# Rotary scores of the sample attention as three products of rounded parts

### Which function is being tuned?

```python
past_ckv = cache_ckv[l][page_table].reshape(bs, n_pages * PAGE_SIZE, MLA_KV_LORA)
past_kr = cache_krope[l][page_table].reshape(bs, n_pages * PAGE_SIZE, MLA_ROPE)
...
s = (jnp.einsum('bqhl,bsl->bhqs', ql, ckv) + jnp.einsum('bqhr,bsr->bhqs', qr, kr)).astype(jnp.float32) * scale
s = jnp.where((k_pos[None, :] <= qp[:, None])[None, None], s, -jnp.inf)
p = jax.nn.softmax(s, axis=-1).astype(ckv.dtype)
return jnp.einsum('bqhs,bsl->bqhl', p, ckv)
```

### Which lines change?

The rotary keys of a step are no longer copied once by VectorE. ScalarE writes them rounded (`R4H`, type fp32r), right after the last of its key groups; VectorE subtracts the rounded copy from the same PSUM bank and writes the rest (`R4L`), after `accumulate(s - 1)` and before its copy of the probabilities. The rotary query blocks are split in the same way once a layer (`QRH`, `QRL`). In `scores` the fp32 product gives way to three fp32r products, hi by hi, lo by hi and hi by lo, for both halves. TensorE waits for the semaphore of the rest before the scores, and before it writes again into the PSUM bank of the rotary keys. The space for the new tiles comes from the page slots, five in place of six.

```diff
--- before.py
+++ after.py
@@ -1258,6 +1258,7 @@
 
         o = r1
         QLAT = at("q_latT", o, [P, SB, H, ST]); o += up(TS * H * 4)
+        o_qrb = o
         QRB = at("q_rope_blocks", o, [P, SB, 2, H, ST]); o += up(SB * 2 * 64 * 4)
         CKS = at("ckv_sample", o, [TS, P]); o += up(512)
         WUV = at("w_uv", o, [P, H * VD]); o += up(H * VD * 4)
@@ -1662,14 +1663,16 @@
 
 
         o = o_keep
-        NSL = 6
+        NSL = 5
         PW = KT_N * L // NCH
         TN = KT_N // NCH
         NS = SB * NCH
         PG = at("pages", o, [P, NSL, PW]); o += up(NSL * PW * 4)
         PK = at("pages_kr", o, [P, 2, KT_N * ROPE]); o += up(2 * KT_N * ROPE * 4)
         K4 = at("keysT", o, [P, 2, TN, P]); o += up(2 * TN * P * 4)
-        R4 = at("keys_krT", o, [P, 2, 4 * P]); o += up(2 * 4 * P * 4)
+        R4H, R4L = at("keys_krT_hi", o, [P, 2, 4 * P]), at("keys_krT_lo", o + 8 * P * 4, [P, 2, 4 * P]); o += up(4 * 4 * P * 4)
+        QRL = at("q_rope_lo", o_qrb, [P, SB, 2, H, ST])
+        QRH = at("q_rope_hi", o, [P, SB, 2, H, ST]); o += up(SB * 2 * 64 * 4)
         o_pd = o
         PD = at("dec_probs", o, [P, 2, 2, 4 * P]); o += up(2 * 8 * P * 4)
         PDT = at("dec_probsT", o, [P, 2, 2, 4, P]); o += up(2 * 8 * P * 4)
@@ -1704,14 +1707,17 @@
 
                 return PG[:, s % NSL, t * L:t * L + L]
 
-            KG, A_GROUPS, D_GROUPS = 5, (0, 1, 3), (2, 4)
+            KG, A_GROUPS, D_GROUP = 5, (0, 1, 3), 2
+            s_rh, s_rl, s_qh, s_ql = (sem(x) for x in ("krT_rounded", "krT_rest", "q_rope_rounded", "q_rope_rest"))
 
             def kept(n):
 
                 s, i = divmod(n, KG)
                 if i in A_GROUPS:
                     return s_ka, 3 * s + A_GROUPS.index(i) + 1
-                return s_kd, 2 * s + D_GROUPS.index(i) + 1
+                if i == KG - 1:
+                    return s_rl, s + 1
+                return s_kd, s + 1
 
             with nc.Block() as block:
                 @block.gpsimd
@@ -1758,13 +1764,15 @@
                     def scores(s):
                         b = s // NCH
                         pe.wait_ge(s_ka, 3 * (s + 1))
-                        pe.wait_ge(s_kd, 2 * (s + 1))
+                        pe.wait_ge(s_kd, s + 1)
+                        pe.wait_ge(s_rl, s + 1)
                         if s:
                             pe.wait_ge(s_ex, s)
-                        for y in range(2):
-                            r = slice(64 * y, 64 * y + 64)
-                            pe.matmul(bank(3 + y), QRB[r, b].rearrange("p f h t -> p (f h t)"), R4[r, s % 2, :],
-                                      start=True, stop=True)
+                        for i, (q, k) in enumerate(((QRH, R4H), (QRL, R4H), (QRH, R4L))):
+                            for y in range(2):
+                                r = slice(64 * y, 64 * y + 64)
+                                pe.matmul(bank(3 + y), q[r, b].rearrange("p f h t -> p (f h t)").bitcast(F32R),
+                                          k[r, s % 2, :].bitcast(F32R), start=(i == 0), stop=(i == 2))
                         k4 = K4[:, s % 2].rearrange("p (i f) k -> p i f k", f=4)
                         for y in range(2):
                             for f in range(2):
@@ -1806,6 +1814,7 @@
                     ins.then_inc(s_nv, 1)
                     keys(0)
                     pe.wait_ge(s_na, 1)
+                    pe.wait_ge(s_ql, 1)
                     for s in range(NS):
                         scores(s)
                         if s + 1 < NS:
@@ -1841,8 +1850,7 @@
                     if s >= 2:
                         eng.wait_ge(s_s, s - 1)
                     src = bank(n % 3)
-                    dst = K4[:, s % 2, 4 * i:4 * i + 4].rearrange("p t k -> p (t k)") if i < 4 else R4[:, s % 2, :]
-                    copy(dst, src).then_inc(done, 1)
+                    copy(K4[:, s % 2, 4 * i:4 * i + 4].rearrange("p t k -> p (t k)"), src).then_inc(done, 1)
 
                 def probs_turned(eng, copy, s, y, done):
                     eng.wait_ge(s_t, 2 * s + y + 1)
@@ -1852,10 +1860,18 @@
 
                 @block.scalar
                 def _(act):
+                    def rope_rounded(s):
+                        n = KG * s + KG - 1
+                        act.wait_ge(s_k, n + 1)
+                        if s >= 2:
+                            act.wait_ge(s_s, s - 1)
+                        act.copy(R4H[:, s % 2, :].bitcast(F32R), bank(n % 3)).then_inc(s_rh, 1)
                     act.wait_ge(s_nx, 1)
                     act.activation(SN2, SN2, ACT.Exp).then_inc(s_ne, 1)
+                    act.copy(QRH.bitcast(F32R), QRB).then_inc(s_qh, 1)
                     for i in A_GROUPS:
                         key_group(act, act.copy, 0, i, s_ka)
+                    rope_rounded(0)
                     for s in range(NS):
                         b, c = divmod(s, NCH)
                         if s + 1 < NS:
@@ -1870,6 +1886,7 @@
                                        bias=NMR[:, b, c + 1:c + 2], accum_out=LSP[:, s:s + 1]).then_inc(s_ex, 1)
                         if s + 1 < NS:
                             key_group(act, act.copy, s + 1, A_GROUPS[2], s_ka)
+                            rope_rounded(s + 1)
                         probs_turned(act, act.copy, s, 1, s_pa)
                     act.wait_ge(s_fp, 2)
                     act.activation(FND[:, 0, :], bank(1)[:, 0:SB], ACT.Exp).then_inc(s_fw, 1)
@@ -1910,15 +1927,24 @@
                                                  bank(7)[:, (s % 2) * L:(s % 2) * L + L], ALU.mult, ALU.add).then_inc(s_acc, 1)
                         dve.wait_ge(s_acc, s + 1)
 
-                    for i in D_GROUPS:
-                        key_group(dve, dve.tensor_copy, 0, i, s_kd)
+                    def rope_rest(s):
+                        dve.wait_ge(s_rh, s + 1)
+                        if s >= 2:
+                            dve.wait_ge(s_s, s - 1)
+                        dve.tensor_tensor(R4L[:, s % 2, :].bitcast(F32R), bank((KG * s + KG - 1) % 3), R4H[:, s % 2, :],
+                                          ALU.subtract).then_inc(s_rl, 1)
+                    key_group(dve, dve.tensor_copy, 0, D_GROUP, s_kd)
+                    rope_rest(0)
+                    dve.wait_ge(s_qh, 1)
+                    dve.tensor_tensor(QRL.bitcast(F32R), QRB, QRH, ALU.subtract).then_inc(s_ql, 1)
                     for s in range(NS):
                         maximum(s)
                         if s + 1 < NS:
-                            for i in D_GROUPS:
-                                key_group(dve, dve.tensor_copy, s + 1, i, s_kd)
+                            key_group(dve, dve.tensor_copy, s + 1, D_GROUP, s_kd)
                         if s:
                             accumulate(s - 1)
+                        if s + 1 < NS:
+                            rope_rest(s + 1)
                         probs_turned(dve, dve.tensor_copy, s, 0, s_pd)
                     accumulate(NS - 1)
                     dve.wait_ge(s_fp, 1)
```

### What does the profiler show before the change?

How to read it: one execution, slowest core, us unless ns; L and a number is a source line. 1 busy time by engine, 2 the same in 40 slices (tenths; PEclk the granted TensorE clock), 3 DMA queues, 4 the chain that set the end, 5 groups by cost and what they waited for, 6 DMA issues and landing times. The chain is left out here.

```text
span 3621.5 us, 54209 instructions
## 1 busy us (share of the span) xinstructions
PE 3392.2 (94%) x22788; PEld 2927.1 (81%) x22788; DVE 1468.0 (41%) x2880; ACT 1179.2 (33%) x2238; POOL 194.2 (5%) x252
## 2 busy tenths in 40 slices
PE   6987998998999999999989879999989999999997
PEld 5864556666999999999979445666679999999997
DVE  5136665445432223232532466644444232222324
ACT  5235554444241121212331545634424211111124
POOL 0011211110000000000000121011100000000000
PEclk9998999998999999999989879999989999999998
DMA  5144003442011111111011620044310111111111
GB/s 209 32 145 152 26 1 118 163 162 70 18 36 41 47 44 50 39 50 43 23 52 30 229 87 1 1 175 164 129 47 18 53 42 47 40 48 42 50 49 50
DMA packets 93750, 255.59 MB, mean 71 GB/s; under 512 B 11547, under 2 KB 45629, under 8 KB 82630
## 3 DMA queue, kind: packets, MB, share of 16 engines
q1 hardware_dynamic: 81990, 168.24, 14.2%
q0 software_dynamic: 11520, 83.89, 6.5%
HBM read 245.59 MB, written 6.51 MB: 70 GB/s over the span
## 5 line engine op out<-in xcount | busy, mean ns | idle before, releaser
L398 PE MATMUL psum<-h_hi,w_ffn_hi 128*128 128x384 f32 (+1 forms) x2112 | 696.6, 330 | 0.4 <-DVE h_lo L2203 0.4
L400 PE MATMUL psum<-h_hi,w_ffn_lo 128*128 128x384 f32 (+1 forms) x2112 | 693.3, 328 | 0.0
L399 PE MATMUL psum<-h_lo,w_ffn_hi 128*128 128x384 f32 (+1 forms) x2112 | 683.5, 324 | 0.0
L398 PEld LDWEIGHTS psum<-h_hi,w_ffn_hi 128*128 128x128 f32 x2112 | 396.4, 188 | 1.6 <-issue 1.0
L399 PEld LDWEIGHTS psum<-h_lo,w_ffn_hi 128*128 128x128 f32 x2112 | 396.4, 188 | 0.0
L400 PEld LDWEIGHTS psum<-h_hi,w_ffn_lo 128*128 128x128 f32 x2112 | 395.6, 187 | 0.0
L398 PE MATMUL psum<-ffn_act_hi,w_ffn_hi 128*128 128x384 f32 (+1 forms) x906 | 295.9, 327 | 0.0
L400 PE MATMUL psum<-ffn_act_hi,w_ffn_lo 128*128 128x384 f32 (+1 forms) x906 | 295.7, 326 | 0.0
L384 DVE SCALAR_TENSOR_TENSOR xT<-psum,adaT,xT 128x384 f32<-128x384 f32 (+1 forms) x240 | 136.3, 573 | 392.7 <-PE psum L400 392.7
L399 PE MATMUL psum<-ffn_act_lo,w_ffn_hi 128*128 128x384 f32 (+1 forms) x906 | 295.4, 326 | 0.0
L2219 DVE TENSOR_TENSOR ffn_act<-silu_tmp,psum 128x384 f32<-128x384 f32 x132 | 70.3, 533 | 543.4 <-PE psum L400 543.4
(11 more groups left out here) (388 smaller groups left out, 5948.6 us busy)
## 6 DMA issues: line engine op xcount, KB each, us to landing
w_ada_pair<-in_w_ada SPq DMA_DIRECT2D x48, 1024.0 KB, 5.1
w_ffn<-in_w_gu SPq DMA_DIRECT2D x88, 512.0 KB, 3.4
w_ffn<-in_w_down SPq DMA_DIRECT2D x32, 384.0 KB, 3.1
w_ada_first<-in_w_ada SPq DMA_DIRECT2D x4, 2048.0 KB, 21.1
w_out<-in_w_out SPq DMA_DIRECT2D x16, 512.0 KB, 7.3
w_ffn<-in_w_down SPq DMA_DIRECT2D x22, 320.0 KB, 2.9
w_in_T<-in_w_in_T SPq DMA_DIRECT2D x12, 512.0 KB, 4.5
z<-in_x_prompt SPq DMA_DIRECT2D x8, 512.0 KB, 6.5
```

The costliest lines, as they stand in the source:

```text
L398: pe.matmul(o, wh, xh, start=first, stop=False)
L399: pe.matmul(o, wh, xl, start=False, stop=False)
L400: return pe.matmul(o, wl, xh, start=False, stop=last)
```

### How fast was the old version?

| what | value |
|---|---|
| time, median of 3 runs (lowest to highest) | 3633.04 us (3632.13 to 3633.92) |
| profiled execution: its span | 3621.5 us |
| TensorE matmul busy | 3392.2 us, 94% |
| TensorE weight load busy | 2927.1 us, 81% |
| VectorE busy | 1468.0 us, 41% |
| ScalarE busy | 1179.2 us, 33% |
| TensorE matmul busy in 680 to 720 us (inside the stage of the first layer) | 40.00 of 40.00 us, granted clock 1.00 |
| VectorE and ScalarE busy in the same stretch | 18.85 and 15.88 us |
| DMA in the same stretch | 159 GB/s, 45% of the DMA engines' time |

### What did the forecast say?

TensorE was taken to bound the sample attention; a shorter product chain and a new wait nearly cancelled, -5 to +6 us over 64 steps, plus perhaps 2 us a layer for the query split, giving 3635 us, range 3620 to 3650.

### What happened to the run time?

New time over old: 1.008, so slower.

The changed kernel takes 3655.54 us (median of 6 runs, 3648.34 to 3671.14); the kernel before takes 3631.14 us on the same chips. The ratio is 1.008, 95% interval 1.0064 to 1.0096: 24.4 us slower.

The account below looks back on a forecast made before the run.

Parts of the forecast that it names:

- TensorE bounds the stage: Sample attention: TensorE is busy throughout, a step takes 8.26 us, and only a shorter TensorE chain can gain.
- the products on the two halves of the array run side by side: Rotary scores: the halves overlap, so three products take 0.70 us, up to 0.88 with exposed weight loads.
- the cadence predicted: Rotary scores: an fp32r product of 512 columns needs about 0.23 us.
- The gain: Rotary scores: three products in place of 1.06 us of TensorE save 0.18 to 0.36 us a step.
- The new wait: Scores of step s+1: TensorE waits for VectorE's rest behind the accumulation, released at 698.56 instead of 698.28, 0.28 us.
- The query split: Once a layer: adds perhaps 2 us at most, mostly under the first page fetches.
- Five slots suffice: Page slots: five are enough, at 159 GB/s and 45% of DMA time.
- ScalarE's rounding off the path: Each step: rounding follows the copy ending at 696.48, is done at 697.07, and is no part of the wait.
- the predicted sum: Gain and wait together: between 0.08 us less and 0.10 us more a step, -5 to +6 us over 64 steps.

Follow-up runs that it names:

- the kernel with the rest first: The changed kernel with VectorE's subtraction of the rotary rest moved ahead of the accumulation: 3632.33 us against 3632.74 before the change, ratio 1.000.
- the one with both moves: The changed kernel with the subtraction ahead of the accumulation and the query split ahead of the first key copies: 3623.6 us against 3630.16 before the change, ratio 0.998.

### Why was the prediction wrong?

It said 3635 us, 3620 to 3650, no real difference; the changed kernel took 3655.5 us against 3631.1, ratio 1.008 (1.0064 to 1.0096).

The main cause is a new wait of TensorE in every step of the sample attention. The scores need the subtracted rest of the rotary keys; VectorE makes it only after accumulating the values of the step before, and those values are what TensorE has just finished. TensorE therefore stands for 0.43 us in each step after the first of a layer (from the start of turning the probabilities to the start of the scores 1.45 us in place of 1.02), and the three products give back only 0.17. A step went from 8.26 to 8.51 us, which makes 15.8 of the 23.4 us by which the two stages grew; the rest is at their starts. Shown twice: with the subtraction put ahead of the accumulation, and nothing else changed, a step took 8.09 us and the kernel 3632.3 us, level with before (3632.7); and in the kernel before, with its fp32 product, the copy of the rotary keys put behind the accumulation was enough to make a step 8.52 us and the kernel 16.7 us slower (ratio 1.0055).

Point by point:

- **That TensorE bounds the stage, and that the products on the two halves of the array run side by side: right.** The second product of 512 columns, both halves, starts 0.23 us ahead of the third, just the cadence predicted. Six halves one after another at that cadence would take 1.38 us; they took 0.89. The Trainium skill ("TensorE: Matmul & The Clock Gate", Part 3, packing small matmuls) says that matmuls placed in different row groups of the array run concurrently; the trace agrees. The Trainium skill ("FP8 and Floating Point Precision", TensorE Precision Notes) counts four passes for true fp32; this bears on why three fp32r products are shorter than one fp32 product, and the trace agrees in so far as one fp32 pair holds TensorE for 1.06 us, 4.6 times the 0.23 us of an fp32r pair, and the three pairs for 0.89 us.
- **The gain, put at 0.18 to 0.36 us a step: just outside its low edge.** It is 0.17 us. The three products are 0.31, 0.23 and 0.35 us from start to next start; only the middle one keeps the cadence, and what holds up the first and the last wasn't tested. The middle of the range, 0.27, was 0.10 too much, 6 us over 60 steps.
- **The new wait: the chain was right, the size was the step that failed.** Predicted were 0.28 us: values, handover, 0.35 us of accumulation, 0.69 us of subtraction, and a handover of 0.1 us to TensorE. In the kernel before, with its rotary copy put behind the accumulation, it is so (0.28 us measured, handover 0.11). In the changed kernel it is 0.43 us, since the first product starts 0.26 us after VectorE's end. That is 9 us over 60 steps. Making the late copy a subtraction changed nothing (8.52 us a step both ways), and the same fp32r products started 0.15 us after the same rest at the first scores of a stage, with the query split moved ahead. So neither the subtraction nor the fp32r type explains the 0.26 us by itself, and the cause of the extra 0.15 us in the steps stays open.
- **The query split, put at 2 us a layer at most and "mostly under the first page fetches": wrong.** VectorE subtracts the query blocks (1.22 us) right between the first keys and the first scores, so nothing hides it. The first scores came 2.0 and 1.4 us later, and the first step then took 9.3 us in place of 7.06, both layers 7.9 us in all. Part of it is the clock, in the windows of the changed kernel (engines' busy us, then the granted clock):

```profile
610.00:620.00 10.00, 7.42 (x37) 6.59 (x35) 3.73 (x4) 2.34 (x4) 2.51 (x3) 0.62 0.99 403
620.00:630.00 10.00, 8.56 (x48) 4.85 (x46) 3.36 (x5) 3.93 (x8) 0.00 (x0) 0.83 0.49 204
630.00:640.00 10.00, 9.65 (x83) 6.06 (x79) 3.83 (x7) 3.91 (x8) 0.93 (x1) 1.00 0.22 68
```

  TensorE stood 2.58 us for the query split, up to 619.4 us. The clock had risen meanwhile (1.00 in 618 to 620) and fell back once TensorE went on: 0.73 in the next 2 us, 0.50 in 622 to 624. With the split put ahead of the first key copies TensorE stood 1.54 us, the clock stayed at 1.00, and the first step took 7.76 us in place of 9.35. That one move took 2.6 us off the way to the first scores and 3.1 us off the first steps, both layers together. The remaining 2.2 us are the longer chain of rounding and subtraction, ahead of the first scores and in the first step.
- **Five slots suffice: right.** Alone they gave a ratio of 0.9994 (0.9979 to 1.0009).
- **ScalarE's rounding off the path: right in the steady steps, wrong in the first one.** In a steady step it ends at 695.08, before TensorE leaves the values at 695.36. In the first step of a layer the subtraction waits for it, and TensorE stands 0.87 us in place of 0.43.

Together: 6 us of gain that wasn't there, 9 us of longer wait and 8 us at the start make 23 us, against 24.4 measured; the predicted sum had come out near zero. Each term was small; all three had been sized too kindly, and they added up. With the subtraction ahead of the accumulation and the query split ahead of the first key copies the kernel takes 3623.6 us against 3630.2 before, ratio 0.998 (0.997 to 0.9991). So three products gain a little, and their placing was the fault.

### What carries over to other kernels?

Where a product needs an extra result from another engine, walk that engine's program in its fixed order: what stands ahead of the new instruction, and on what it waits, sets the release. Here two swapped calls on an engine that is only 44% busy in the steps (17.67 of 40 us) were worth 23 us. Work done once a stage and placed between the first data and the first use was paid in full here (1.2 to 1.5 us a layer), and a second time in the clock (1.5 to 1.6 us a layer); put it where the engine waits for data anyway. And when several small terms nearly cancel, the slack of each handover belongs in the sum as a term: 0.15 us in 60 steps were 9 us.

### What did the runs show of the hardware?

- How long after VectorE's recorded end a waiting product of 512 columns starts is not one number. In the steps it was 0.26 us for fp32r products behind the rest and 0.10 to 0.11 us for fp32 ones behind a copy or a subtraction. At the first scores of a stage it was 0.15 us for both, and 0.10 us for fp32r products behind the query split. Without a wait both kinds started 1.02 us behind the start of turning.
- Three fp32r products of 64 rows and 512 columns, each on both halves of the array, held TensorE for 0.89 us, one fp32 product for 1.06 us.
- A subtraction of 512 columns with one input in PSUM and one in SBUF took 0.69 us and released TensorE as early as a plain copy of the same size (1.29 and 1.30 us after turning).
- The same instructions in the stages ahead of the change took from 587.1 to 604.3 us up to the first page fetch in the eight profiled executions, with a granted clock of 0.85 and 0.77 from 200 to 400 us in two of them. A difference of two spans of this kernel can hold that much that no edit made.
- After TensorE stood 2.58 to 2.63 us at the start of the stage the granted clock fell back from 1.00 to 0.50 for some 3 us, in all four such starts; after 1.54 or 0.88 us at the same place it stayed at 1.00, in six. At the end of the stage it fell during the last values in the kernel with the rest first (3.53 us in place of 1.97) and not in the one with both moves, whose instructions there are the same.
- TensorE standing for 0.43 us in every 8.5 us step did not cost clock: the granted clock stayed 1.00 through the steps (38.58 of 40 us busy).
